# A row of maxima in attention goes through DRAM instead of TensorE and ScalarE

## The diff under test

`turn_row` and `take_row` are gone. SyncE writes `mx4` to a DRAM row, waits for it, and reads it back into the queries' row. The maximum pass takes each fourth query of the block as its weights, so that partition p of `mx4` holds the queries 4p to 4p+3 and the DRAM row is in order. The keys' constant row is -1 in place of +1. SyncE's loop now goes by slots.

```diff
+    d["max_row"] = nc.dram_tensor("max_row", (2, 512), F32, kind="Internal").ap()
...
-        mx4 = [sb(f"mx4_{b}", [P, 4]) for b in range(2)]
+        mx4 = [sb(f"mx4_{b}", [P, 4], F32R) for b in range(2)]
...
+                def load_row(n):
+                    g0, h, qb = starts[n]
+                    dst = qT[h % 2][0][KQ:KQ + 1, 512 * qb:512 * (qb + 1)].bitcast(F32)
+                    sp.wait_ge(s["mx4_made"], n + 1)
+                    sp.dma_start(d["max_row"][n % 2].rearrange("(p q) -> p q", q=4), mx4[n % 2][:].bitcast(F32)
+                                 ).then_inc(row_out[n % 2], 16)
+                    sp.wait_ge(row_out[n % 2], 16 * (n // 2 + 1))
+                    sp.dma_start(dst, d["max_row"][n % 2].unsqueeze(0)).then_inc(row_in[n % 2], 16)
...
                 load(0)
                 load(1)
-                for n, (g0, h, qb) in enumerate(starts):
-                    if qb == 0 and 1 <= h < MH - 1:
+                for g in range(-AHEAD, TOTAL + 1):
+                    if g in row_slot:
+                        load_row(row_slot[g])
+                    if g >= SLOTS and g % SLOTS == 2 and g // SLOTS < MH - 1:
+                        h = g // SLOTS
                         sp.wait_ge(s["scored"], h * SLOTS)
                         sp.wait_ge(s["mixed"], h * SLOTS)
                         load(h + 1)
-                    sp.wait_ge(s["o_made"], n + 1)
...
+                    if g in out_slot:
+                        store_out(out_slot[g])
...
-                            qt, kb = 4 * qb + r // 2, 2 * (r % 2) + z
+                            q, kb = r // 2, 2 * (r % 2) + z
...
-                        ins = pe.matmul(ps[:, unit_bank(n) + z, :], qT[b][0][0:KQ, qt * P:(qt + 1) * P],
+                        fourth = slice(512 * qb + q, 512 * (qb + 1), 4)
+                        ins = pe.matmul(ps[:, unit_bank(n) + z, :], qT[b][0][0:KQ, fourth],
                                         kT[b][0][0:KQ, kb * 512:(kb + 1) * 512], start=True, stop=True)
...
                     if j % 8 == 0:
-                        pe.wait_ge(s["row_made"], block_no(g) + 1)
+                        n = block_no(g)
+                        pe.wait_ge(row_in[n % 2], 16 * (n // 2 + 1))
...
-                def turn_row(n):
-                    pe.wait_ge(s["mx4_made"], n + 1)
-                    wait_bank7(pe, "row", n)
-                    for q in range(4):
-                        ins = pe.matmul(ps[0:1, 7, q * P:(q + 1) * P], mx4[n % 2][:, q:q + 1], c.ident,
-                                        start=True, stop=True)
-                    ins.then_inc(s["row_turned"], 1)
...
-                def take_row(n):
-                    g0, h, qb = starts[n]
-                    a.wait_ge(s["row_turned"], n + 1)
-                    a.activation(qT[h % 2][0][KQ:KQ + 1, 512 * qb:512 * (qb + 1)], ps[0:1, 7, :], ACT.Copy, scale=-1.0
-                                 ).then_inc(s["row_made"], 1)
...
-                    for part, value in ((kT[b][0][KQ:KQ + 1, :], 1.0), (kT[b][1][KQ:KQ + 1, :], 0.0),
+                    for part, value in ((kT[b][0][KQ:KQ + 1, :], -1.0), (kT[b][1][KQ:KQ + 1, :], 0.0),
```

More of the change, by code:

```diff
@@ L1074, in attention_phase @@
         o_out = [c.sem(f"m_o_out{b}") for b in range(2)]
-        names = ("constant_rows scored hi_made raw_made lo_made mixed unit_scored unit_reduced mx4_made row_turned row_made "
+        names = ("constant_rows scored hi_made raw_made lo_made mixed unit_scored unit_reduced mx4_made "
                  "oT_made out_turned den_made o_made").split()
         s = {n: c.sem("m_" + n) for n in names}
+        row_out = [c.sem(f"m_row_out{b}") for b in range(2)]
+        row_in = [c.sem(f"m_row_in{b}") for b in range(2)]
         NBH = NB * MH
@@ L1085, in attention_phase @@
         out_slot = {g0 + (8 if qb < 4 else 2): n for n, (g0, h, qb) in enumerate(starts)}
[L1086 to L1098, removed]
         def unit_bank(n):
@@ L1118, in load, with store_out @@
                                      ).then_inc(v_in[b], 16)
+                def load_row(n):
[6 more added lines that the diff above has]
+                    sp.dma_start(dst, d["max_row"][n % 2].unsqueeze(0)).then_inc(row_in[n % 2], 16)
+                def store_out(n):
+                    g0, h, qb = starts[n]
+                    sp.wait_ge(s["o_made"], n + 1)
+                    sp.dma_start(d["o"][4 * qb:4 * qb + 4, :, h, :].rearrange("t p e -> p t e"), o[n % 2][:]
+                                 ).then_inc(o_out[n % 2], 16)
                 load(0)
                 load(1)
-                for n, (g0, h, qb) in enumerate(starts):
-                    if qb == 0 and 1 <= h < MH - 1:
+                for g in range(-AHEAD, TOTAL + 1):
[3 more added lines that the diff above has]
+                        h = g // SLOTS
                         sp.wait_ge(s["scored"], h * SLOTS)
@@ L1127, in _ @@
                         load(h + 1)
-                    sp.wait_ge(s["o_made"], n + 1)
-                    sp.dma_start(d["o"][4 * qb:4 * qb + 4, :, h, :].rearrange("t p e -> p t e"), o[n % 2][:]
-                                 ).then_inc(o_out[n % 2], 16)
+                    if g in out_slot:
+                        store_out(out_slot[g])
                 for b in range(2):
@@ L1148, in unit @@
                         if qb < 4:
-                            qt, kb = 4 * qb + r // 2, 2 * (r % 2) + z
+                            q, kb = r // 2, 2 * (r % 2) + z
                         else:
-                            qt, kb = NTP + 2 * r + z, 4
-                        ins = pe.matmul(ps[:, unit_bank(n) + z, :], qT[b][0][0:KQ, qt * P:(qt + 1) * P],
+                            q, kb = 2 * r + z, 4
+                        fourth = slice(512 * qb + q, 512 * (qb + 1), 4)
+                        ins = pe.matmul(ps[:, unit_bank(n) + z, :], qT[b][0][0:KQ, fourth],
                                         kT[b][0][0:KQ, kb * 512:(kb + 1) * 512], start=True, stop=True)
@@ L1191, in mix @@
                     ins.then_inc(s["mixed"], 1)
-                def turn_row(n):
-                    pe.wait_ge(s["mx4_made"], n + 1)
-                    wait_bank7(pe, "row", n)
-                    for q in range(4):
-                        ins = pe.matmul(ps[0:1, 7, q * P:(q + 1) * P], mx4[n % 2][:, q:q + 1], c.ident,
-                                        start=True, stop=True)
-                    ins.then_inc(s["row_turned"], 1)
                 def turn_out(n):
                     pe.wait_ge(s["oT_made"], n + 1)
-                    wait_bank7(pe, "out", n)
+                    wait_from_one(pe, s["o_made"], n)
                     for q in range(4):
@@ L1213, in _ @@
                         unit(g + AHEAD)
-                    if g in row_slot:
-                        turn_row(row_slot[g])
                     if 0 <= g < TOTAL:
@@ L1248, in _ @@
                         exponentials(g + LATE)
-                    if g in row_slot:
-                        take_row(row_slot[g])
             @block.gpsimd
@@ L1281, in reduce @@
                         v.wait_ge(s["unit_reduced"], n + 1)
-                        wait_from_one(v, s["row_turned"], m - 1)
+                        if m >= 2:
+                            v.wait_ge(row_out[m % 2], 16 * (m // 2))
                         if qb < 4:
```

## The program it belongs to

```python
def mla_attention(q_nope, q_rope, k_nope, k_rope, v):
    ...
        s = (jnp.einsum('bqhd,bkhd->bhqk', qn, k_nope)
             + jnp.einsum('bqhd,bkd->bhqk', qr, k_rope)).astype(jnp.float32) * scale
        p = jax.nn.softmax(s, axis=-1).astype(v.dtype)
        return jnp.einsum('bhqk,bkhd->bqhd', p, v)
```

## Baseline

| what | value |
|---|---|
| time, median of 3 (lowest to highest) | 3884.38 us (3883.72 to 3888.82) |
| the profiled execution: its own time, its span | 3887.53 us, 3885.8 us |
| PE busy in the span | 3559.1 us (92%) |
| attention: first load issued, first maximum matmul, first score matmul | 885.73, 897.57, 911.99 us |
| row turns (L1197): matmuls, busy | 320, 42.2 us |
| ScalarE's copies of the row (L1235) | 40, 23.5 us |
| weight loads of the maximum pass (L1152) | 544, mean 194 ns |
| PE busy, granted clock, 911 to 917 us | 6.00 of 6.00 us, 0.50 |
| PE busy, granted clock, 917 to 925 us | 8.00 of 8.00 us, 0.95 |
| PE busy, granted clock, 1158 to 1190 us | 32.00 of 32.00 us, 1.00 |

### Profiler output for the unedited kernel

How to read it: one execution, slowest core, us unless ns; L and a number is a source line. 1 busy time by engine, 2 the same in 40 slices (tenths; PEclk the granted TensorE clock), 3 DMA queues, 4 the chain that set the end, 5 groups by cost and what they waited for, 6 DMA issues and landing times. The chain is left out here.

```text
span 3885.8 us, 51505 instructions
## 1 busy us (share of the span) xinstructions
PE 3559.1 (92%) x19453; PEld 2991.9 (77%) x19453; DVE 2205.4 (57%) x3803; ACT 1532.3 (39%) x1959; POOL 218.2 (6%) x132
## 2 busy tenths in 40 slices
PE   5999969997999999999599739999999999999991
PEld 4888868875777777776477628999999999999991
DVE  4444457766777777776355454555555555545545
ACT  2111134444666666666223213433333333333335
POOL 0000000001000000000011100100000000000100
PEclk9999989998999999999899859999999999999995
DMA  2112145656211222200433124555555555555546
GB/s 105 60 59 74 53 156 202 217 212 140 53 20 39 55 53 53 53 8 5 144 135 135 76 87 142 162 168 169 158 176 157 157 172 163 167 167 157 165 127 241
DMA packets 314712, 470.46 MB, mean 121 GB/s; under 512 B 79073, under 2 KB 215009, under 8 KB 311905
## 3 DMA queue, kind: packets, MB, share of 16 engines
q1 hardware_dynamic: 302816, 426.94, 34.8%
q0 software_dynamic: 11776, 41.95, 5.1%
HBM read 352.83 MB, written 116.00 MB: 121 GB/s over the span
## 5 line engine op out<-in xcount | busy, mean ns | idle before, releaser
L63 PE MATMUL psum<-xeT_hi,w_hi 128*128 128x320 f32 x2048 | 635.2, 310 | 0.0
L64 PE MATMUL psum<-xeT_lo,w_hi 128*128 128x320 f32 x2048 | 633.5, 309 | 0.0
L65 PE MATMUL psum<-xeT_hi,w_lo 128*128 128x320 f32 x2048 | 633.5, 309 | 0.0
L1915 ACT ACTIVATE w_hi<-w_raw 128x2048 fp32r<-128x2048 f32 x192 | 358.6, 1908 | 295.5 <-PE psum L65 199.5
L1993 DVE TENSOR_TENSOR w_lo<-w_raw,w_hi 128x2048 fp32r<-128x2048 f32 x192 | 432.3, 2285 | 40.3 <-ACT w_hi L1915 40.3
L1228 ACT ACTIVATE p_hi<-psum 128x1024 fp32r<-128x1024 f32 x272 | 279.1, 1026 | 360.6 <-PE psum L65 360.6
L1275 DVE TENSOR_REDUCE mx<-psum 128x1 f32<-128x1024 f32 x256 | 312.9, 1224 | 168.9 <-PE psum L1152 168.9
L63 PEld LDWEIGHTS psum<-xeT_hi,w_hi 128*128 128x128 f32 x2048 | 385.1, 188 | 1.0
L64 PEld LDWEIGHTS psum<-xeT_lo,w_hi 128*128 128x128 f32 x2048 | 385.2, 188 | 0.6
L65 PEld LDWEIGHTS psum<-xeT_hi,w_lo 128*128 128x128 f32 x2048 | 385.2, 188 | 0.0
L1293 DVE TENSOR_TENSOR p_lo<-p_raw,p_hi 128x1024 fp32r<-128x1024 f32 x272 | 333.2, 1225 | 82.8 <-ACT p_raw L1230 79.5
(11 more groups left out here) (323 smaller groups left out, 6835.2 us busy)
## 6 DMA issues: line engine op xcount, KB each, us to landing
w_raw<-in_w_gate SPq DMA_DIRECT2D x64, 1024.0 KB, 6.2
w_raw<-in_w_up SPq DMA_DIRECT2D x64, 1024.0 KB, 9.4
w_raw<-in_w_down SPq DMA_DIRECT2D x64, 1024.0 KB, 5.2
rec<-rec SPq DMA_DIRECT2D x20, 768.0 KB, 3.6
recb<-rec SPq DMA_DIRECT2D x20, 768.0 KB, 5.1
xa<-in_x SPq DMA_DIRECT2D x20, 512.0 KB, 4.4
xb<-in_x SPq DMA_DIRECT2D x20, 512.0 KB, 6.0
xo<-in_x SPq DMA_DIRECT2D x20, 512.0 KB, 3.4
```

Source lines behind the costliest of these rows:

```text
L63: pe.matmul(out, a[0], b[0], start=first, stop=False)
L64: pe.matmul(out, a[0], b[1], start=False, stop=False)
L65: return pe.matmul(out, a[1], b[0], start=False, stop=last)
L1915: a.activation(w_hi[n % 4][:], raw[n % 4][:], ACT.Copy).then_inc(s["hi_made"], 1)
```

## A guess before measuring

TensorE was taken to bound attention. Stalls of 84 and 28 us plus 12 for half clock, less 45 for the turns, gave +79 us, 3963 us; 3 more for strided weights made 3966 us, range 3935 to 4010.

## Timing with the edit

The kernel now needs 2.0% more time.

| | median | lowest to highest | runs |
|---|---|---|---|
| before, same chip | 3886.09 us | 3883.72 to 3888.82 | 4 |
| after | 3964.57 us | 3963.35 to 3966.57 | 4 |

The changed kernel takes 1.0202 times as long (95% interval 1.0185 to 1.022): 78.5 us more. The profiled execution of it has a span of 3963.1 us, against 3885.8.

The account below looks back on a forecast made before the run.

Parts of the forecast that it names:

- The row turns: In attention's TensorE stream, removing 40 row turns was to save 1.12 us each, 45 us in all.
- Two DMAs in a row: Ahead of each block's first score, the row's write and read were to take some 4.5 us, within 6.3 us.
- The first row: At the start, the second load holds SyncE until 932.15 us; the row arrives near 939, not 911: 28 us.
- Six rows: In six heads, the second row's write queues behind the last value DMA: a 14 us stall each, 84 us.
- The low clock behind each of the six waits: After each of six stalls, TensorE runs some microseconds at half clock: 2 us lost each, 12 in all.
- The strided weights: In the maximum pass, stride-4 weights may load more slowly; a small slowdown hides, with 3 us added for it.
- the 84 us: Total stall forecast for second rows in six heads, 14 us each, behind SyncE's blocked issue and the load's transfer.
- The strongest way to a faster kernel that was named: Small DMAs pass the load's transfers, SyncE's issue isn't really blocked, no row is late: 3840 us; chance of faster 0.06.

## Afterwards

### Why the prediction was right, and where it was off

The main cause of the 78.5 us is that a block's row of maxima now travels by DMA, and that seven of the 40 rows do so while a head's load is under way. TensorE waited 100.6 us for the seven, and 0 for the other 33. With the same DMAs and only the loads moved behind the row (three slots later, and the second head's from the start to the same place), the kernel took 3851.8 us, 35.8 less than before the change; the waits fell to 3.4 us.

Point by point:

- The row turns were reckoned as 45 us of TensorE's stream (a slot of 4.36 us against 3.24, 40 times). That held: with the loads moved, attention from its first maximum matmul to its last result took 913.0 us in place of 951.7. Adding the 3.4 us wait and 2.1 for strided weights to the 38.7 gives 44 us.
- Two DMAs in a row were said to fit into 6.3 us where nothing is in their way. They did: in the changed kernel 33 such rows were all in time, and with the loads moved behind the row a row DMA took 1.7 us in the median.
- The first row was forecast to come 28 us late, held by the second head's load: it was waited for 27.7 us.
- Six rows were forecast 14 us late each, 84 in all. They were 12.2 us late, 72.9 in all: this term was sized too large. From the load's first issue to the row's arrival I had reckoned 27.6 us; it was 26.0 (1067.57 to 1093.59). The load landed 0.6 us sooner after its start (24.2 against 24.8 us), the row's write came 0.1 us behind it and not 0.8, and the read took 1.7 us and not 2.
- The low clock behind each of the six waits was put at 2 us, 12 in all: it was 2.0 to 2.6 each, 14 in all. TensorE was full before the wait, idle for 12 us, and then had half the clock for up to 5.6 us.
- The strided weights had an allowance of 3 us: alone, with the turn kept, they cost 2.1 us in attention (3.5 in the whole time, with an interval from 0 to 7). The load took 309 ns against 188 and stayed nearly hidden.

So the terms as measured are 72.9 + 27.7 + 14 + 2.1 - 44 = some 73 us in place of the 82 that were forecast, and attention grew by 73.9. That the total of 3966 us is as near as 1.4 us to the 3964.6 measured is partly luck: the kernel before took 1.7 us more beside it than in the earlier runs, and the changed kernel's span has 3.5 us more ahead of attention, where nothing was changed.

One step behind the 84 us was only half the truth. The prediction laid the lateness on SyncE's queue: its issue blocked by the last value DMA, and the row's write behind the load's transfers there. Two runs took that apart.

- With the row's DMAs issued by GpSimd on another queue and the loads left alone, the write went out 11.3 us sooner, as soon as the maxima were ready, but took 9.0 us, and the row arrived only some 4 us sooner: 58.9 of the 100.6 us of waiting were still there (kernel 3924.5 us). So 42 us of the waiting go with SyncE's blocked issue and its queue, 25.4 in the six heads and 16.2 at the first row (issue and queue aren't told apart), and some 59 us stay on a queue of the row's own.
- With the loads on GpSimd and the rows on a free SyncE the write took 11.5 us, and 58.0 us were left (3922.1 us). That isn't the same saving again: the loads began 5.1 to 5.4 us earlier against the row there, because they no longer stood behind a store, and the six waits were 5.2 us shorter in the mean. Counted from the load's first issue the row came as late as in the changed kernel, after 25.7 to 26.4 us against 26.0 to 26.6. Only the first row gained by the free SyncE, 11.3 us.

What the late rows have in common is a load under way, which kept the DMA engines 0.95 busy in the changed kernel. What the write waits for inside them, and why GpSimd's write got ahead of SyncE's load and SyncE's not of GpSimd's, is not shown by these runs.

The strongest way to a faster kernel that was named, that small DMAs pass the load's and the time is 3840 us, did not come about either. From SyncE the write landed with the load's end, even when the load was on GpSimd's queue. From GpSimd it landed 7 us ahead of the load's end, but after 9.0 us and with a read of 4.5 us behind it, where the schedule leaves some 6.4 us for both.

The Trainium skill, page "DMA: Bandwidth & Descriptors", section "Issuing engines are not separate DMA queues", says that DMAs of SyncE, ScalarE and GpSimd run on the same 16 DMA engines whoever starts them, and that issuing from several engines saves only the time of the issue, usually small beside the DMA. These runs agree with the first part: a row that fell into a load came late from either engine. The second part was not small here: the last value DMA's issue alone held SyncE for 14.6 us, and with the rows on GpSimd 42 us of waiting went.

The same page, section "Queues, rings and completion order", says that the write which raises a DMA's semaphore lands only after all earlier writes of that DMA engine, of other queues too. With the loads on GpSimd the trace fits it: the row's write landed at 1073.0 us, the load at 1072.7. With the rows on GpSimd the write landed at 1066.3, ahead of the load's end (1053.52 + 20.1 = 1073.6), but the load's last DMA left SyncE's issue only at 1068.6, behind the row's. How one DMA engine mixes two queues is not shown by these runs.

The Trainium skill's page "SBUF — State Buffer", section "Door 1: The DMA port swizzle", says that reads within one 16-byte line run at full bandwidth and that each step to another line costs extra. With a stride of four fp32 values each read is in a line of its own, and the weight load's 309 ns in place of 188 agrees. The same note gives 4 fp32 as how far one can stride for free; for this weight load that did not hold, though the kernel's time hardly shows it, since the load hides.

### What to carry to other kernels

Work taken off the busiest engine and given to DMA is paid by what else the DMA engines do at that time: look for the bulk transfer in the schedule, not for the small one's latency on an idle queue. A separate queue is a partial remedy at best (for the rows on GpSimd it won 42 of 100.6 us; for the loads on GpSimd the six late rows won only what the earlier start of the load gave); issuing the bulk transfer after the short one that is waited for won nearly all of it, at no cost that these runs show. When a transfer moves to another engine, check also what that engine no longer waits for: its start may shift, and the gain with it. And when TensorE waits some 12 us, add the time at half the clock behind it, here about a fifth of the wait.

### What the runs showed of the hardware

- The issue of a DMA can hold its engine for long: the second of two value DMAs (640 KB in pieces of 256 bytes) kept SyncE for 14 to 18 us. GpSimd issued the same DMA in 1.32 us, and it landed as soon (19.6 us after its issue, against 19.9).
- With the loads out of the way a row DMA of 2 KB took 1.4 us at best and 1.7 in the median; beside a load the write took 9.0 us (from GpSimd, load on SyncE) and 11.5 us (from SyncE, load on GpSimd), though it was on another queue than the load's. About one such load SyncE's queue moved 4.85 MB in 6624 packets, two stores among them, and GpSimd's 4.59 MB in 768; whether that has to do with the two times is open.
- Weights read with a stride of 16 bytes load in 309 ns in place of 188 (medians, 96 partitions by 128 columns). Matmuls start each 0.23 us, two of the 14 in a slot have such weights, and hardly anything of it is seen in the time (2.1 us for 544 loads): a load longer in the trace than the step between matmuls need not slow them.
